# Sample-row output projection in four 32-column tiles of the array

## The diff under test

The sample rows' two output steps become one. For each of the eight slices `m` of the contraction, four matmuls of 256 columns write to four groups of 16 partitions (0, 32, 64, 96) of one bank, with the stationary operand placed at array columns 0, 32, 64 and 96. The residual is loaded into, added in and stored from that layout, in four pieces each. The step stands after the second attention gate of the third tile, where the second half stood. The planner takes 1.2 us for it.

```diff
+def sample_output(line):
+    line.take_bank("out", SMP, 0, 1)
+    line.pe(1.2, "out", SMP, 0, 1)
+    line.on("DVE", line.now + LAG["out"], "out", SMP, 0, 1)
+    line.read_out(line.now + LAG["out"] + 1.2, "out", SMP, 0, 1)
+    line.on("SP", line.now + 1.5, "out", SMP, 0, 1)
...
-        if t == 2 and GA0 <= j < GA0 + 2:
-            output(line, SMP, 0, j - GA0)
+        if t == 2 and j == GA0 + 1:
+            sample_output(line)
...
+        def xr_count(m):
+            return 16 * (m // 2 + 1 + (3 if m % 2 == smp_out % 2 and m >= smp_out else 0))
+        def y_count(m):
+            return 16 * (m // 2 + (3 if m % 2 == smp_out % 2 and m > smp_out else 0))
...
+                    if src == SMP:
+                        pe.wait_ge(s_mixs, 1)
+                        pe.wait_ge(s_dve, max(C.by_dve[("pp", src, g)] for g in range(4)))
+                        bank_free(pe, ("out", src, b, nh))
+                        for m in range(8):
+                            pe.wait_ge(s_wout[m], 16)
+                            for i in range(4):
+                                ins = h.matmul(bank[32 * i:32 * i + N, 0:256], mixTs[:, m, 0:N],
+                                               wout[:, m, i * 256:(i + 1) * 256], start=(m == 0), stop=(m == 7),
+                                               tile_position=(0, 32 * i))
+                        ins.then_inc(s_fill, 1)
+                        continue
...
-                        ins = h.matmul(bank[0:rows, :], mx[:, m, b * 128:b * 128 + rows],
+                        ins = h.matmul(bank[:], mixT[src % 2][:, m, b * 128:(b + 1) * 128],
                                        wout[:, m, nh * 512:(nh + 1) * 512], start=(m == 0), stop=(m == 7))
...
+                    if src == SMP:
+                        for i in range(4):
+                            q = slice(32 * i, 32 * i + N)
+                            ins = h.tensor_tensor(out=ysb[m % 2][q, 0:256], in0=bank_of(step)[q, 0:256],
+                                                  in1=xr[m % 2][q, 0:256], op=ALU.add)
+                        ins.then_inc(s_dve, 1)
+                        continue
...
                     sp.wait_ge(s_dve, C.by_dve[step])
-                    h.dma_start(out=dst, in_=ysb[m % 2][0:rows, :]).then_inc(s_y[m % 2], 16)
+                    for xo, dst, q in out_parts(m):
+                        h.dma_start(out=dst, in_=ysb[m % 2][q, 0:xo.shape[1]]).then_inc(s_y[m % 2], 16)
                     if m + 2 < len(C.oblk):
-                        x_src, _, rows = out_rows(m + 2)
-                        h.dma_start(out=xr[m % 2][0:rows, :], in_=x_src).then_inc(s_xr[m % 2], 16)
+                        for xo, _, q in out_parts(m + 2):
+                            h.dma_start(out=xr[m % 2][q, 0:xo.shape[1]], in_=xo).then_inc(s_xr[m % 2], 16)
```

More of the change, by code:

```diff
@@ L406, in __init__ @@
                 self.filled[("sx",)] = len(self.filled) + 1
-            if kind == "out" and st[3] == 0:
+            if kind == "out" and (st[3] == 0 or st[1] == SMP):
                 self.oblk.append((st[1], st[2]))
@@ L609, in hT_of @@
             return hTs if src == SMP else mixT[1] if src == HALO else hT[src % 2]
+        smp_out = C.oblk.index((SMP, 0))
+        def xr_count(m):
+            return 16 * (m // 2 + 1 + (3 if m % 2 == smp_out % 2 and m >= smp_out else 0))
+        def y_count(m):
+            return 16 * (m // 2 + (3 if m % 2 == smp_out % 2 and m > smp_out else 0))
         def kcol(t):
@@ L728, in _ @@
                     src, b, nh = step[1], step[2], step[3]
-                    mx, rows = (mixTs, N) if src == SMP else (mixT[src % 2], 128)
                     bank = bank_of(("out", src, b, nh))
+                    if src == SMP:
[10 more added lines that the diff above has]
+                        continue
                     if kind == "out1":
[L732 to L735, removed]
+                        pe.wait_ge(s_mixa, src * 4 + b + 1)
                         pe.wait_ge(s_dve, max(C.by_dve[("pp", src, g)] for g in range(4)))
@@ L1029, in _ @@
                     m = C.oblk.index((src, b))
-                    rows = N if src == SMP else 128
                     dve.wait_ge(s_fill, C.filled[step])
-                    dve.wait_ge(s_xr[m % 2], 16 * (m // 2 + 1))
+                    dve.wait_ge(s_xr[m % 2], xr_count(m))
                     if m >= 2:
-                        dve.wait_ge(s_y[m % 2], 16 * (m // 2))
-                    h.tensor_tensor(out=ysb[m % 2][0:rows, nh * 512:(nh + 1) * 512], in0=bank_of(step)[0:rows, :],
-                                    in1=xr[m % 2][0:rows, nh * 512:(nh + 1) * 512], op=ALU.add).then_inc(s_dve, 1)
+                        dve.wait_ge(s_y[m % 2], y_count(m))
+                    if src == SMP:
[5 more added lines that the diff above has]
+                        continue
+                    h.tensor_tensor(out=ysb[m % 2][:, nh * 512:(nh + 1) * 512], in0=bank_of(step)[:],
+                                    in1=xr[m % 2][:, nh * 512:(nh + 1) * 512], op=ALU.add).then_inc(s_dve, 1)
                 elif kind == "kt":
@@ L1151, in x_rows, with out_parts @@
                 return xh[r0:r0 + 128, :]
-            def out_rows(m):
+            def out_parts(m):
                 src, b = C.oblk[m]
                 if src == SMP:
-                    return xs_d, ys_d, N
+                    return [(xs_d[:, i * 256:(i + 1) * 256], ys_d[:, i * 256:(i + 1) * 256],
+                             slice(32 * i, 32 * i + N)) for i in range(4)]
                 r0 = src * TT + b * 128
-                return xh[128 + r0:128 + r0 + 128, :], y_d[r0:r0 + 128, :], 128
+                return [(xh[128 + r0:128 + r0 + 128, :], y_d[r0:r0 + 128, :], slice(0, 128))]
             nmisc = 0
@@ L1177, in _ @@
                     for m in range(2):
-                        h.dma_start(out=xr[m][:], in_=out_rows(m)[0]).then_inc(s_xr[m], 16)
+                        h.dma_start(out=xr[m][:], in_=out_parts(m)[0][0]).then_inc(s_xr[m], 16)
                 elif kind == "out" and step[3] == 1:
                     m = C.oblk.index((step[1], step[2]))
-                    _, dst, rows = out_rows(m)
                     sp.wait_ge(s_dve, C.by_dve[step])
-                    h.dma_start(out=dst, in_=ysb[m % 2][0:rows, :]).then_inc(s_y[m % 2], 16)
+                    for xo, dst, q in out_parts(m):
+                        h.dma_start(out=dst, in_=ysb[m % 2][q, 0:xo.shape[1]]).then_inc(s_y[m % 2], 16)
                     if m + 2 < len(C.oblk):
-                        x_src, _, rows = out_rows(m + 2)
-                        h.dma_start(out=xr[m % 2][0:rows, :], in_=x_src).then_inc(s_xr[m % 2], 16)
+                        for xo, _, q in out_parts(m + 2):
+                            h.dma_start(out=xr[m % 2][q, 0:xo.shape[1]], in_=xo).then_inc(s_xr[m % 2], 16)
                 elif kind == "sld":
@@ L1220, in _ @@
             nout = len(C.oblk)
-            sp.wait_ge(s_y[0], 16 * ((nout + 1) // 2))
-            sp.wait_ge(s_y[1], 16 * (nout // 2))
+            for m in range(nout, nout + 2):
+                sp.wait_ge(s_y[m % 2], y_count(m))
     return nc
```

## The program it belongs to

```python
def _merge(x, attn_o, g_a, pool_o, g_p, w_out):
    mixed = jnp.concatenate([attn_o * jax.nn.silu(g_a), pool_o * jax.nn.silu(g_p)], axis=-1)
    return x + mixed @ w_out          # mixed: rows x 1024, w_out: 1024 x 1024

def reference(...):
    q, k, v, g_a, u, g_p = _project(hp, norm_w[l], w_in[l], q_norm_w[l], k_norm_w[l])   # prompt rows
    a_o = _attn_prompt(q, k, v, sinks[l])         # window of 128, attention sinks
    p_o = _pool(u_ext, 0, w_pool[l], pool_scale[l])
    hp = _merge(hp, a_o, g_a, p_o, g_p, w_out[l])
    q, k, v, g_a, u, g_p = _project(hs, norm_w[l], w_in[l], q_norm_w[l], k_norm_w[l])   # sample rows
    a_o, k_new, v_new = _attn_sample(q, k, v, cache_k[l], cache_v[l], sinks[l])
    p_o = _pool(u_ext, PAST_LEN, w_pool[l], pool_scale[l])
    hs = _merge(hs, a_o, g_a, p_o, g_p, w_out[l])
```

## Where the time went without the edit

| | us |
|---|---|
| time, median of 3 runs (lowest, highest) | 293.99 (293.07, 294.84) |
| time of the profiled execution | 294.52 |
| its span, slowest core (spans of all cores) | 292.9 (286.8 to 292.9) |
| TensorE matmul busy | 259.2 (89%) |
| ScalarE busy | 162.3 (55%) |
| VectorE busy | 156.7 (53%) |
| GpSimd busy | 84.8 (29%) |
| share of TensorE in the chain that ended last | 73% |

### Its profile

The page is one execution under the profiler, slowest core; times in us unless marked ns, Lnnn a source line. Parts: engine busy times, 40 slices in busy tenths (PEclk is TensorE's granted clock), DMA queues, the critical chain, the costliest instruction groups (busy, mean ns, idle before and its releaser), DMA issues.

```text
span 292.9 us, 5054 instructions; the slowest of 8 cores (286.8 to 292.9 us)
## 1 busy us (share of the span) xinstructions
PE 259.2 (89%) x1623; PEld 121.4 (41%) x1623; DVE 156.7 (53%) x234; ACT 162.3 (55%) x278; POOL 84.8 (29%) x84
## 2 busy tenths in 40 slices
PE   5259796866698999999999999999999999999992
PEld 1236332333543466454455345344533444433340
DVE  1651221499755773406896985124564725277651
ACT  4624675758277895357958543227685643454410
POOL 0340000164766266100130683000056470003210
PEclk9999997979799999999999998899999999999998
DMA  6799997232607997400403024027928371057774
GB/s 166 242 143 153 168 166 238 88 123 92 217 1 98 180 217 220 77 1 2 143 18 134 0 84 144 0 66 151 203 49 216 110 192 45 0 178 200 233 211 186
DMA packets 11690, 37.76 MB, mean 129 GB/s; under 512 B 1952, under 2 KB 2496, under 8 KB 11521
## 3 DMA queue, kind: packets, MB, share of 16 engines
q1 hardware_dynamic: 8111, 29.14, 34.0%
q0 software_dynamic: 3264, 8.00, 18.0%
q10 hardware_dynamic: 290, 0.30, 0.4%
HBM read 36.76 MB, written 11.21 MB: 164 GB/s over the span
## 4 chain that ended last, share of the span: by engine, by line
PE 73%; DMA 8%; ACT 7%; issue 5%; DVE 3%; DVEq 1%; POOL 0%; SPq 0%; ACTq 0%; POOLq 0%
PE B L672 36%; PE B L741 17%; DMA xb<-xh 3%; PE BS L704 3%; PE BDEN L720 3%; PE B L667 3%; DMA win<-w_in 3%; DMA xr<-xh 2%; PE BPV L724 2%; PE B L632 2%; PE B L682 2%; ACT PT L907 2%; ACT hn L836 2%; PE B L653 1%; PE B L694 1%
## 5 line engine op out<-in xcount | busy, mean ns | idle before, releaser
L672 PE MATMUL B<-hT,win 128*128 128x512 bf16 x544 | 130.8, 390 | 2.9 <-DMA win<-w_in 2.0
L672 PEld LDWEIGHTS B<-hT,win 128*128 128x128 bf16 x544 | 53.1, 100 | 67.3 <-issue 12.8
L741 PE MATMUL B<-wout,mixT 128*128 128x512 bf16 x256 | 60.6, 379 | 0.0
L1132 POOL TENSOR_TENSOR mixT<-rden,sga 128x512 bf16<-128x512 f32 x16 | 22.9, 1432 | 120.9 <-DVE rden L1026 120.9
L1012 DVE TENSOR_TENSOR PT<-PT,cstf 128x1024 bf16<-128x1024 bf16 x32 | 27.0, 844 | 30.9 <-ACT PT L907 30.7
L907 ACT ACTIVATE PT<-BS 128x1024 bf16<-128x1024 f32 x32 | 32.7, 1022 | 16.0 <-PE BS L704 13.1
L1121 POOL TENSOR_TENSOR pta<-uT 128x527 f32<-128x527 f32 x16 | 21.2, 1322 | 58.7 <-ACT uT L870 39.3
L741 PEld LDWEIGHTS B<-wout,mixT 128*128 128x128 bf16 x256 | 23.5, 98 | 28.4 <-issue 3.6
L1035 DVE TENSOR_TENSOR ysb<-B,xr 128x512 f32<-128x512 f32 (+1 forms) x34 | 23.3, 687 | 19.8 <-PE B L741 14.0
L943 DVE SCALAR_TENSOR_TENSOR hn<-xb,st,nwb_s 128x1024 bf16<-128x1024 f32 x16 | 22.1, 1383 | 4.8 <-ACT st L842 4.0
L856 ACT ACTIVATE sq<-B 128x512 bf16<-128x512 f32 (+2 forms) x22 | 12.3, 562 | 17.6 <-PE B L672 15.3
(11 more groups left out here) (121 smaller groups left out, 272.4 us busy)
## 6 DMA issues: line engine op xcount, KB each, us to landing
xb<-xh SPq DMA_DIRECT2D x16, 512.0 KB, 7.8
xr<-xh SPq DMA_DIRECT2D x16, 512.0 KB, 6.0
y<-ysb SPq DMA_DIRECT2D x16, 512.0 KB, 4.0
win<-w_in POOLq DMA_DIRECT2D x9, 512.0 KB, 18.9
wout<-w_out POOLq DMA_DIRECT2D x8, 256.0 KB, 9.1
nks<-ck SPq DMA_DIRECT2D x3, 256.0 KB, 7.8
nvs<-cv SPq DMA_DIRECT2D x3, 256.0 KB, 7.0
ysb<-xh SPq DMA_DIRECT2D x1, 512.0 KB, 10.7
```

The costliest lines, as they stand in the source:

```text
L672: ins = h.matmul(bank[:, 0:T], win[:, j, k, :], H[:, k, 0:T], start=(k == 0), stop=(k == 7))
L741: ins = h.matmul(bank[0:rows, :], mx[:, m, b * 128:b * 128 + rows], wout[:, m, nh * 512:(nh + 1) * 512], start=(m == 0), stop=(m == 7))
L1132: h.tensor_tensor(out=mixT[t % 2][:, 0:4, b * 128:(b + 1) * 128], in0=rden[:].rearrange("p (c q) -> p c q", c=4), in1=sga[:, :, b * 128:(b ...
```

## Forecast, written ahead of the run

The prediction took TensorE to set the pace around the change. With 1.4 us for the new step in place of 3.64 us, it summed 294.0 - 2.2 = 291.8 us, range 290.8 to 293.9.

## Timing with the edit

The edit saved 0.89% of the run time.

| | before | with the change |
|---|---|---|
| median of 12 runs each, us | 294.31 (293.07 to 295.81) | 292.14 (290.97 to 293.09) |
| span of the profiled execution, slowest core, us | 292.9 | 290.3 |
| TensorE matmul busy, us | 259.2 | 256.2 |
| VectorE busy, us | 156.7 | 157.1 |

The ratio of the times is 0.9911, with a 95% interval from 0.9888 to 0.9933. The medians differ by 2.17 us; the ratio times 294.31 us is a gain of 2.62 us, between 1.97 and 3.30 us. Slow runs are left out of every median and ratio in this document: one of 330.67 us with two tiles and one of 294.44 us of before.

A forecast was written before the change was run, and what follows sets the result against it.

The forecast's parts named there:

- That the step lies on the path: Sample output: two steps of 1.82 us each lie on TensorE's chain of waits, so the saving should reach the end.
- That tiles overlap: Sample output: four column tiles overlap as attention-sum pairs do (0.21 to 0.22 us per pair), eight quartets taking 0.9 us.
- The size of the step: New sample output step: 1.4 us with its start, from issuing 32 matmuls in 1.2 us; 2.2 us leave the path.
- The other bound that was named: Streaming in the new sample output step: eight quartets of 256 columns, 8 x 0.114 = 0.9 us, if four tiles overlap.
- The way to slower: Sample step: tiles run in turn, no gain; lower clock for 5 us loses 1.7 us, giving 295.7 us; slower chance 0.09.
- What was counted as nothing: Beside the sample step: VectorE adds at most 1.4 us more; four SyncE stores, about 0.33 us each, delay the residual load.

## Afterwards

### Why the prediction was right

**The main cause.** The kernel became 0.89% faster by the ratio (0.9888 to 0.9933 of the time before; 0.74% by the medians) because four column tiles of TensorE work at the same time. The sample output took 3.64 us of TensorE in two halves before and takes 0.98 us now. Joined into one step without tiles, it took 3.55 us and the kernel 0.9979 of before (0.9952 to 1.0007); the joining itself is worth about 0.19 us, with a neighbouring pooling projection that takes 0.22 instead of 0.32 us. With the four tiles kept but forced one after another by waits, it took 4.52 us and the kernel 1.0000 of before (0.9971 to 1.0029), with all the rest of the change in place.

**That the step lies on the path.** The prediction said that TensorE sets the pace there and that the saving would reach the end. It did: from the end of the sample step to the last pair of attention matmuls the chain takes 84.20 us before and 84.27 us with the change. Its reason was too broad, though: it said that every later entry of the chain is TensorE, but in the last 15.1 us of before it goes by VectorE, ScalarE, SyncE and a load of residual rows. These start from that last pair, so the saving reached the end all the same.

**That tiles overlap.** The prediction took this from pairs of two tiles in the attention sums, 0.21 to 0.22 us per pair where one matmul of 512 columns takes about as long, and carried it to four. This held: with two tiles of 512 columns in place of the four of 256 the step took 1.83 us, with the four 0.98 us. The Trainium skill, page "TensorEngine Tiling (Array Packing)", section "Key Properties", says that different tiles can load weights and multiply in parallel; the trace agrees, with 32 weight loads and matmuls in the 0.98 us in which one tile, kept apart from the others by waits, gets through eight.

**The size of the step.** The prediction's sum took 1.4 us for the new step, by an issue rate of 0.038 us per matmul read from tiny ones, and so a saving of 2.2 us. The step took 0.98 us, so that term was too large by 0.4 us, and the saving on the chain was 2.66 us. Issuing did not limit: the four matmuls of a quartet began within about 10 ns, and the quartets 0.109 us apart, as far as the matmuls of a tile that works alone. The other bound that was named, eight times the streaming of 256 columns, 0.9 us, was the better one. The predicted 291.8 us is 0.3 us from the measured 292.14 us, and the 2.2 us are close to the 2.17 us between the medians. That closeness is luck: by the ratio the gain is 2.62 us, near the chain's 2.66 us.

**The way to slower.** It asked for no overlap and for a fall of the granted clock after the step. Neither came: the clock was 1.00 (2.4 GHz) in the 5.3 us after the step, and the stretch with 0.66 before it is in both kernels.

**What was counted as nothing.** The four small adds took 1.72 us of VectorE and the four stores 1.73 us of SyncE. The prediction allowed VectorE up to 1.4 us more; it was 0.36 us, since the two adds before took 0.68 us each. The stores took 1.4 us more than the one before. The next load of residual rows left at 195.08 us, against 194.84 us before, where the prediction had it about 1 us earlier. The chain does not pass through any of them. The page of the Trainium skill named above, section "PSUM Bottleneck", warns that reading the results out may become the limit once tiling has made TensorE faster; the trace does not show that here, since TensorE has 5.29 us of projections to do while the 1.72 us of adds run.

### What to carry to other kernels

A matmul with 16 stationary columns streamed as long here as one with 128: 3.55 us for 16 of 512 columns, 5.29 us for 24. If its result can be cut into pieces along the streamed columns, the pieces can go to column tiles and run side by side, and the step shrank here almost by the number of tiles (1.83 us for two, 0.98 us for four, against 3.55 us for none). Interleave the tiles in the innermost loop, and check first in the chain of waits that TensorE sets the pace there, since the gain was worth just what the step lost. Split adds and transfers are the price; here they cost nothing that could be seen, in a stretch where their engines had idle time.

### What the runs showed of the hardware

With the tiles' loops exchanged, so that all eight matmuls of one tile came before those of the next, the step took 2.31 us, not the 3.5 us of work in turn: up to 8 matmuls were under way in a tenth of a microsecond, against 4 with a wait after each tile and 16 with the tiles interleaved. Overlap between tiles thus does not need neighbouring instructions, though interleaving gives far more of it. The starts in the trace (four alone, twelve pairs, four alone, 0.109 us from one to the next) fit a tile that begins when the one before it has four matmuls left to start: 20 starts, 2.2 us. Were a tile to begin only beside the last matmul of the one before, there would be 29 starts, 3.2 us. Why it is four, and whether it is four for other shapes, was not tried.

A wait of TensorE for its own last matmul has a price that can be estimated: with one after each of the first three tiles the step took 4.52 us, against 3.55 us for the same columns streamed in one go over the whole array. That is 0.97 us more, or 0.32 us for a wait. The chain of that run gives 0.31 us: 1.18 us from the second tile's start to the third's, with 8 x 0.109 = 0.87 us of matmuls.

A change between matmuls of 128 and of 16 stationary columns costs a little too. In the kernel before, the first matmul of the other kind starts 0.31 us after its forerunner, where matmuls of one kind start 0.216 us apart. Two sample halves have four such changes and one joined step two, which is 2 x 0.09 us, or the 0.19 us that the joining is worth.
